# Attention's products of values gathered into four stretches a tile in place of nine

## What was changed

The full heads' products move to steps 4, 6 and 9 (three, three and two of a sample tile's eight blocks; two, one and one of a prompt tile's four). The local heads' two or three blocks all come at step 12, behind that step's turn. The waits that stood ahead of the first block go with it.

```diff
-        VALUES_B_STEPS = (3, 4, 5, 6, 7, HEADS + 1)
+        VALUES_B_STEPS = (4, 6, HEADS + 1)
...
-                if j == 3:
+                if j == VALUES_B_STEPS[0]:
                     for b in range(2):
                         pe.wait_ge(t_out[b], part.half(i + 1))
                     pe.wait_ge(oT_out[A], i + 1)
...
-                upto = [round(part.n * k / 8) for k in (0, 2, 3, 4, 5, 6, 8)]
+                upto = [round(part.n * k / 8) for k in (0, 3, 6, 8)]
...
-                    if HEADS + 3 <= j < HEADS + 6:
+                    if j == HEADS + 4:
                         lo, hi = edges(first, last)
-                        if j == HEADS + 3 and start:
+                        for b in range(2):
+                            pe.wait_ge(t_out[b], part.half(i) + HEADS // 2)
+                        if start:
                             pe.wait_ge(late_copied[0], 3)
-                        if j == HEADS + 3:
-                            for b in range(2):
-                                pe.wait_ge(t_out[b], part.half(i) + HEADS // 2)
-                            if not start:
-                                pe.wait_ge(oT_out[B], i)
-                        b = j - HEADS - 3
-                        if lo <= b < hi:
-                            values(va[s], A, [b], lo, hi)
+                        else:
+                            pe.wait_ge(oT_out[B], i)
+                        values(va[s], A, list(range(lo, hi)), lo, hi)
```

## What the kernel has to compute

```python
h = rmsnorm(x, g_attn); qa, ka, va, qb, kb, vb = split(h @ w_in)
oa = window_sink_attention(qa, ka, va, sink, rel_bias)   # 8 heads, 128-query tiles, 384 keys
ob = axial_qknorm_attention(qb, kb, vb, gq, gk)          # 8 heads, every key (1,024 or 512)
x = x + concat(rmsnorm(oa), rmsnorm(ob)) @ w_out
x = x + expert_choice_moe(rmsnorm(x))                    # 16 experts
x = rmsnorm(x + sigmoid(rmsnorm(x) @ w_ple_gate) * (p @ w_ple_proj))
```

## Baseline

| what | us |
|---|---|
| median of three runs (lowest to highest) | 1466.58 (1465.59 to 1468.96) |
| the profiled execution's own time; its span | 1468.08; 1466.3 |
| TensorE matmul busy | 1403.2 (96%) |
| VectorE busy | 924.2 (63%) |
| ScalarE busy | 715.2 (49%) |
| of 300 to 350 us (sample tiles): TensorE, VectorE, ScalarE busy | 49.08, 37.12, 34.07 |
| TensorE's waits of 245 to 545 us, by releaser: for exponentials (turns; scores) | 4.2; 3.5 |
| ... for VectorE's copies (local; full heads) | 2.0; 1.1 |

### Profiler output for the unedited kernel

One profiled execution on the slowest core, in us unless ns is written; L12 is line 12 of the kernel. 1 busy time (PEld: TensorE's weight loads), 2 busy tenths in 40 slices (PEclk: granted clock), 3 DMA queues, 4 the chain that ended last, 5 costly groups with the idle time before them and its releaser, 6 DMA issues. The chain is left out here.

```text
span 1466.3 us, 21296 instructions
## 1 busy us (share of the span) xinstructions
PE 1403.2 (96%) x7154; PEld 986.6 (67%) x7154; DVE 924.2 (63%) x1449; ACT 715.2 (49%) x1142; POOL 190.6 (13%) x257
## 2 busy tenths in 40 slices
PE   7999998999999989799999899999999999979997
PEld 5888886655565555588888565666666665648885
DVE  5644446777778887236888667667666676633343
ACT  5444436776667877222214545444445444523332
POOL 1211110000000000011002111112211121021221
PEclk9999999999999999899999999999999999999998
DMA  9544456152212231534336778877887778752331
GB/s 352 172 146 156 150 182 232 68 215 97 78 61 97 71 132 65 189 132 155 121 122 221 302 295 276 275 254 250 273 258 254 270 255 267 257 146 91 142 127 72
DMA packets 83031, 266.79 MB, mean 182 GB/s; under 512 B 8688, under 2 KB 36976, under 8 KB 67488
## 3 DMA queue, kind: packets, MB, share of 16 engines
q1 hardware_dynamic: 74752, 238.80, 45.1%
q0 software_dynamic: 7168, 25.17, 7.5%
q10 hardware_dynamic: 1056, 2.11, 0.4%
HBM read 201.55 MB, written 66.60 MB: 183 GB/s over the span
## 5 line engine op out<-in xcount | busy, mean ns | idle before, releaser
L2201 DVE TENSOR_TENSOR edge_w_lo<-ring,edge_w_hi 128x2048 fp32r<-128x2048 f32 x95 | 218.1, 2296 | 134.0 <-ACT edge_w_hi L2138 134.0
L2138 ACT ACTIVATE edge_w_hi<-ring 128x2048 fp32r<-128x2048 f32 x94 | 180.2, 1918 | 184.6 <-PE moe_p_g L2346 104.9
L1841 PE MATMUL mix_p_big<-kept_out_w,mix_m_hi 128*128 128x512 f32 x384 | 126.1, 410 | 5.6 <-DVE mix_x L1665 3.0
L1214 DVE TENSOR_REDUCE attend_ntop<-attend_p_s 128x1 f32<-128x1024 f32 (+1 forms) x96 | 100.2, 1044 | 47.9 <-PE attend_p_s L1005 47.1
L582 PE MATMUL proj_p_out<-proj_w_hi,proj_h_hi 128*128 128x512 f32 x288 | 116.8, 406 | 9.3 <-DVE proj_w_lo L494 8.1
L1019 PEld LDWEIGHTS attend_p_t<-kept_ident_r,attend_probs_r 128*128 128x128 f32 x896 | 96.0, 140 | 36.1 <-ACT attend_probs L1151 11.7
L2354 PE MATMUL moe_p_gu<-ring,moe_xT_r 128*64 128x512 f32 x512 | 116.9, 598 | 0.0
L1019 PE MATMUL attend_p_t<-kept_ident_r,attend_probs_r 128*128 128x128 f32 x896 | 106.8, 243 | 9.3 <-ACT attend_probs L1151 5.6
L582 PE MATMUL proj_p_out<-proj_w_hi,proj_h_lo 128*128 128x512 f32 x288 | 113.0, 392 | 0.0
L582 PE MATMUL proj_p_out<-proj_w_lo,proj_h_hi 128*128 128x512 f32 x288 | 112.8, 392 | 0.0
L1151 ACT ACTIVATE attend_probs<-attend_p_s,attend_ntop 128x1024 f32<-128x1024 f32 (+1 forms) x96 | 93.4, 974 | 20.7 <-DVE attend_ntop L1214 19.6
(11 more groups left out here) (283 smaller groups left out, 2964.2 us busy)
## 6 DMA issues: line engine op xcount, KB each, us to landing
ring<-in_w_gate SPq DMA_DIRECT2D x32, 1024.0 KB, 5.8
ring<-in_w_up SPq DMA_DIRECT2D x32, 1024.0 KB, 7.0
ring<-in_w_down SPq DMA_DIRECT2D x32, 1024.0 KB, 5.8
qT_d<-proj_qT SPq DMA_DIRECT2D x11, 1024.0 KB, 3.9
proj_xT<-in_xT SPq DMA_DIRECT2D x12, 512.0 KB, 4.0
proj_w_raw<-in_w_in SPq DMA_DIRECT2D x8, 768.0 KB, 6.6
proj_x<-in_x SPq DMA_DIRECT2D x12, 512.0 KB, 5.3
ahead_q<-qT_d SPq DMA_DIRECT2D x6, 1024.0 KB, 5.3
```

Source lines behind the costliest of these rows:

```text
L1214: dve.tensor_reduce(ntop[:, s, head:head + 1], p_s[:, head % 2, 0:part.T], AX.X, ALU.max, negate=True).then_inc(ntop_done, 1)
L1841: mm = pe.matmul(p_out[:, cols], m[:, s, k, :], ww[:, k, cols], start=(k == 0 and n == 0), stop=(k == KC - 1 and n == 2))
L2138: act.activation(w_hi[:, at % SPLIT], raw[:, at % RAW], ACT.Copy).then_inc(hi_made, 1)
L2201: dve.tensor_tensor(w_lo[:, at % SPLIT], raw[:, at % RAW], w_hi[:, at % SPLIT].bitcast(F32), ALU.subtract).then_inc(lo_made, 1)
```

## Measured

The kernel needs nearly the same time, 0.36% more.

The changed kernel took 1471.91 us (median of 10 runs, 1467.97 to 1473.38) against 1466.49 us (median of 10, 1464.27 to 1470.00): a ratio of 1.0036, with a 95% interval of 1.0025 to 1.0047. The profiled execution took 1471.17 us with a span of 1469.4 us, against 1468.08 and 1466.3 us of the one before.

The account below looks back on a forecast made before the run. TensorE was taken to set the pace in sample tiles, waiting only around seams. Stretch savings against longer waits: 0.3 us lost a sample tile, 2 us over seven, prompt tiles about even; expected 1468.5 us, range 1462 to 1475.

Parts of the forecast that it names:

- The price of a stretch: TensorE, each stretch of products: 0.15 us fixed plus about 0.1 us in and out; five fewer save 1.25 us a sample tile.
- The wait for head 2's exponential: Sample tile's seam, nothing at step 3: TensorE waits about 0.7 us, and is back at head 8 about 0.1 us late.
- The local heads' one stretch: Sample tile's end: head 13's scores start near 350.5 not 349.85, head 15's as before; next tile 0.1 to 0.2 us late.
- The sum for a sample tile: Savings and waits together: some 0.3 us lost a sample tile, 2 us over seven.
- Prompt tiles "about even": Prompt tiles: three stretches fewer are worth 0.75 us, but these tiles already wait, so they come out about even.
- The sum of the direct losses: Attention stage: 2 us lost over seven sample tiles, with prompt tiles about even.
- the 0.2% that was held likeliest: Whole kernel's time within 0.2% of before: chance 0.40, against 0.38 for slower and 0.22 for faster.
- The way to 1474 us: Seam of every tile: bunched copies and maxima add another 0.5 us or so, giving about 1474 us; no separate chance given.

## Review

### Why the prediction had the direction and missed the main cause

The kernel became slower by 5.4 us (1466.49 to 1471.91 us). The main cause is TensorE's clock. The first products of the tile before's full heads moved from step 3 to step 4 of a tile's 16 steps. So the seam of two tiles, the stretch from the turn of the local results to those products, in which TensorE has only scores, transposes and waits, grew from 5.79 to 7.53 us, and to its waits of 0.2, 0.2 and 0.4 us came one of 0.69 us. Behind some of these seams the granted clock now fell from 1.00 to 0.50 (1.2 GHz), and three blocks of products took 4.42 us in place of 2.72: 1.70 us a fall. With work that no one reads put into the waits, and nothing else changed, no seam of the trace had a fall, sample tiles 1 to 6 took 198.53 us, which is the 201.90 us of the changed kernel less its two falls, and the whole time went from 1471.91 to 1468.05 us (ratios to before of 1.0036 and 1.0011). With transposes in the waits it was 1468.11 us, and the changed kernel measured again beside that took 1470.69 us. By these times the clock holds 2.6 to 3.9 us of the loss; the rest, some 1.5 to 2.8 us, is longer waits, most of them in the last sample tile and the prompt tiles.

- **The price of a stretch**, forecast at 0.15 us and about 0.1 us more for the way in and out. Five sample tiles lost 3.88 us of busy time for 25 stretches, 0.155 us each: the first part was right. The second was not there: all of TensorE's idle time in these tiles, 4.19 us before and 8.50 us after, lies in waits with a releaser. A sample tile gained some 0.8 us, not 1.25.
- **The wait for head 2's exponential**, forecast at about 0.7 us, measured at 0.69 to 0.70 us in sample tiles 1 to 6. Right. But scores of head 8 then start 15.00 us into the tile against 14.75, so 0.25 us late, where 0.1 us was forecast.
- **The local heads' one stretch**, forecast to move the scores of head 13 later and leave those of head 15 where they were. Counted from the turn that opens the tile, scores of head 13 start 27.66 us in against 26.88, those of head 15 31.50 against 31.33. Nearly right; but the next tile does not start 0.1 to 0.2 us late for it. With the local heads' products gathered alone sample tiles 1 to 6 became 0.54 us shorter, and the kernel took 1467.22 us (a ratio of 1.0009, interval 0.9998 to 1.0020).
- **The sum for a sample tile**, forecast at 0.3 us lost. Without the falls five tiles took 169.32 - 3.40 = 165.92 us against 165.49: 0.1 us a tile. The sign was right, the size three times too large.
- **Prompt tiles "about even"**: this step failed. Four of them took 96.94 us against 95.09, 0.46 us lost a tile. Twelve stretches fewer freed next to nothing (busy time 86.94 to 86.81 us; why so little is not shown), while waits grew by 2 us (idle time 8.15 to 10.13 us): the turn of head 2 now waits 0.56 us, and the scores of head 15 wait 0.48 us for head 13's exponential (lines below). Most of the loss comes with the full heads: gathered alone they made tiles 7 to 11 (the last sample tile and the prompt) 3.43 us longer, 1.53 us of it a fall of the clock, while with the local heads alone gathered, where scores of head 15 wait as long, these tiles took only 0.32 us more than before.

```profile
549.32 0.45 PE L1019 MATMUL attend_p_t<-kept_ident_r,attend_probs_r 128*128 128x128 f32 x3 [0.56 <-ACT attend_probs L1148]
...
566.11 0.50 PE L1004 MATMUL attend_p_s<-ahead_kb,ahead_q 128*128 128x512 f32 x1 [0.48 <-ACT attend_probs L1148]
```

- **The clock was not in the sum at all**: this is the step that cost most. The prediction priced each wait by its length. The sum of the direct losses, forecast at 2 us, measured 2.8 us in the stage (323.96 us before, 326.72 us with the waits filled and no fall), so that the forecast of 1468.5 us is near the time of the kernel without falls, 1468.05 us, and not that of the changed one. Even this is partly luck: the 2 us were forecast in the sample tiles and nothing in the prompt, while tiles 1 to 6 lost 0.6 us and tiles 7 to 11 lost 2.2 us. The time lay inside the range of 1462 to 1475 us, but beyond the 0.2% that was held likeliest.
- **The way to 1474 us**, another 0.5 us at the seam of every tile from bunched copies and maxima. It did not come: a sample tile without a fall took 33.17 to 33.19 us, against 33.06 to 33.14 before. In the traces of this stage what was lost beyond the sum came with a fall of the clock, and only in some tiles.

Where the falls come is not fixed. The three traces of kernels whose first products wait until step 4 show two, one and one; the five traces of the others (before, local heads alone, first stretch at step 3, and both fillings) show none, apart from the two ends of the stage, where all traces have falls. The page "TensorE: Matmul & The Clock Gate" of the Trainium skill says under "What's actually happening" that the throttled state is the default, released by activity, and that the window over which activity is watched runs freely and does not start anew with the kernel. With the first it fits that added work in the waits kept the clock at 1.00, with the second that seams with the same waits (0.69 us for head 2's exponential at 331.42 and at 366.31 us) had a fall in one and none in the other; neither proves it.

What stays open is how many falls a typical timed execution has. Four falls in three traces, at 1.5 to 1.7 us each, make some 2.2 us on average, under the 2.6 to 3.9 us that the filled kernels gained. Of the timed executions only the mean granted clock is known, to 0.001 each. It was 0.9827 and 0.9833 on average in the two sets of the changed kernel, 0.9838 and 0.9841 with products and transposes in the waits, and 0.9844 and 0.9848 before. That has the same order, but the differences of 0.0011 and 0.0008, times 1470 us, are only 1.6 and 1.2 us, an estimate.

### What to carry to other kernels

Before gathering small pieces of work into fewer stretches, look at what the pieces were filling: a piece that stands in a seam where TensorE waits for exponentials was worth more there than the fixed 0.155 us that its stretch cost. Where TensorE waits at a seam that returns tile after tile, price the seam by the clock behind it too, and test that cheaply by putting unread work into the waits: if the time falls and the stretches at half clock are gone from the trace, the waits were costing clock. And judge stages apart: gathered into as few stretches, but with the first one at step 3, sample tiles 1 to 6 were 0.6 us faster than before the change, and the last sample tile and the prompt tiles together 3 us slower.

### What the runs showed of the hardware that was not expected

The clock fell in a stretch in which TensorE was far from idle: busy 7.74 of 9.00 us from 322 to 331 us, with no single wait over 0.69 us. Before the change TensorE was busy 8.08 us from 322 to 331 us, and the clock held. How busy the seam is does not settle it alone: from 1 us ahead of the turn of the local results, the changed kernel's seam with the fall was busy 7.50 of 9.00 us (323.27 to 332.27 us) and the next one, without a fall, 7.47 us (358.18 to 367.18 us). About 0.7 us of added work a tile (as products it cut two waits from 0.39 and 0.69 us to 0.17 and 0.22 us) went with a clock that held in every seam of the trace, products (1468.05 us) and transposes (1468.11 us) alike.
